# First stage of a two-layer encoder: two weight chunks loaded and split in quarters, token tiles turned half a tile ahead

**Profiler page.** How to read it: one execution, slowest core, us unless ns; L and a number is a source line. 1 busy time by engine, 2 the same in 40 slices (tenths; PEclk the granted TensorE clock), 3 DMA queues, 4 the chain that set the end, 5 groups by cost and what they waited for, 6 DMA issues and landing times.

```text
span 491.5 us, 6702 instructions; the slowest of 8 cores (489.2 to 491.5 us)
## 1 busy us (share of the span) xinstructions
PE 459.5 (93%) x2216; PEld 363.6 (74%) x2216; DVE 371.2 (76%) x370; ACT 309.9 (63%) x381; POOL 18.6 (4%) x37
## 2 busy tenths in 40 slices
PE   1799999999999999999999999999997989999984
PEld 1588888888899899897788888854466567877662
DVE  2779665755477677967999998426986879999994
ACT  3554358633433547839978877418846598989872
POOL 0006200000000000000000000000300000000001
PEclk9999999999999999999999999999996899999998
DMA  7994069422296243999999999998899999999931
GB/s 223 316 331 172 2 204 321 160 87 85 85 278 237 92 166 116 317 331 346 346 343 349 342 323 339 344 343 301 298 309 319 333 315 332 340 283 347 347 124 21
DMA packets 17953, 126.18 MB, mean 257 GB/s; under 512 B 1984, under 2 KB 2112, under 8 KB 3072
## 3 DMA queue, kind: packets, MB, share of 16 engines
q1 hardware_dynamic: 17920, 125.76, 76.7%
HBM read 125.49 MB, written 0.26 MB: 256 GB/s over the span
## 4 chain that ended last, share of the span: by engine, by line
PE 68%; issue 12%; DVE 9%; ACT 6%; DMA 3%; SPq 0%; DVEq 0%; ACTq 0%
PE ps L1304 17%; PE ps L1306 16%; PE ps L1305 16%; PE ps L1618 4%; ACT wH L527 3%; DMA xrow<-xw 3%; PE ps L1457 2%; DVE lo_more L868 2%; PE ps L1688 2%; PE ps L1413 1%; DVE wL L868 1%; PE ps L1310 1%; PE ps L1324 1%; PE ps L1311 1%; DVE rows_dve L1152 1%
## 5 line engine op out<-in xcount | busy, mean ns | idle before, releaser
L868 DVE TENSOR_TENSOR wL<-raw,wH 128x2048 fp32r<-128x2048 f32 x61 | 138.6, 2288 | 16.9 <-ACT wH L527 16.9
L527 ACT ACTIVATE wH<-raw 128x2048 fp32r<-128x2048 f32 x61 | 116.4, 1916 | 24.1 <-DMA raw<-weights 10.9
L868 DVE TENSOR_TENSOR lo_more<-raw_more,wH 128x2048 fp32r<-128x2048 f32 x41 | 93.1, 2284 | 3.7 <-ACT wH L527 3.6
L527 ACT ACTIVATE wH<-raw_more 128x2048 fp32r<-128x2048 f32 x41 | 78.2, 1916 | 7.6 <-PE ps L1306 5.3
L1304 PE MATMUL ps<-wH,hnH 128*128 128x512 f32 x96 | 38.4, 400 | 0.1
L1310 PE MATMUL ps<-wH,hf 128*128 128x512 f32 x88 | 36.0, 409 | 2.2 <-DVE lo_more L868 1.4
L1305 PE MATMUL ps<-wH,hnL 128*128 128x512 f32 x96 | 37.4, 389 | 0.0
L1304 PE MATMUL ps<-wH,hfH 128*128 128x512 f32 x88 | 35.3, 401 | 0.3 <-DVE wL L868 0.3
L1305 PE MATMUL ps<-wH,hfL 128*128 128x512 f32 x88 | 34.3, 390 | 0.0
L1306 PE MATMUL ps<-wL,hnH 128*128 128x512 f32 x84 | 32.8, 390 | 0.0
L1618 PE MATMUL ps<-raw,hn 128*128 128x512 f32 x72 | 32.1, 595 | 0.0
(11 more groups left out here) (287 smaller groups left out, 960.0 us busy)
## 6 DMA issues: line engine op xcount, KB each, us to landing
raw<-weights SPq DMA_DIRECT2D x72, 1024.0 KB, 11.1
raw_more<-weights SPq DMA_DIRECT2D x42, 1024.0 KB, 13.0
bias_rows<-rows SPq DMA_DIRECT2D x2, 1024.0 KB, 18.3
xrow<-xw SPq DMA_DIRECT2D x3, 512.0 KB, 14.2
mrow<-mem SPq DMA_DIRECT2D x1, 1024.0 KB, 22.6
x<-xw SPq DMA_DIRECT2D x1, 512.0 KB, 4.1
fin_row<-rows SPq DMA_DIRECT2D x1, 512.0 KB, 16.1
out<-res SPq DMA_DIRECT2D x1, 256.0 KB, 2.9
```

What stands on the lines that cost most here:

```text
L527: A(wH[:, i % HI, :], raw_slots[SLOT[n]], ACT.Copy).then_inc(hi_ready, 1)
L868: V.tensor_tensor(lo_slots[SLOT[n]], raw_slots[SLOT[n]], wH[:, i % HI, :].bitcast(F32), ALU.subtract).then_inc(lo_ready, 1)
```

**Starting point.**

| what | us |
|---|---|
| time before, median of 3 runs | 493.22 |
| the profiled execution: its own time | 493.05 |
| the profiled execution: span of the slowest core (core 6) | 491.5 |
| spans of the 8 cores | 489.2 to 491.5 |
| TensorE busy with products | 459.5 (93%) |
| VectorE busy | 371.2 (76%) |
| ScalarE busy | 309.9 (63%) |
| mean rate of DMA | 257 GB/s |

**Reference program.**

```python
def rmsnorm(x, g):
    xf = x.astype(F32)
    y = xf * lax.rsqrt(jnp.mean(xf * xf, axis=-1, keepdims=True) + EPS)
    return (y * g.astype(F32)).astype(x.dtype)
...
hn = rmsnorm(x, norm_mix_g[layer])
proj = hn @ a_w_in[j] + a_b_in[j]
m_out = hgrn2_mixer(proj[..., :-X_WIDTH], lb_all[layer], a_onorm_g[j])
    # q, fz, i, g = split(h, 4);  v = i
```

**Patch.** The first two chunks are each loaded by four transfers of 128 x 512 elements with a semaphore for each, and ScalarE and VectorE split them quarter by quarter. The constants (`cst`) are issued after the first two quarters, and the order of the memory rows and the bias rows is swapped. Token tile 1 is scaled on ScalarE instead of VectorE. TensorE turns tile 1 within the second half of tile 0's products, and tiles 2 and 3 between the two halves of the tile before, each half starting on its own low part. The rest of the diff counts semaphores without the first two chunks.

```diff
 sp.dma_start(x[:, :], xw[0]).then_inc(in_x, 16)
+fetch_quarter(0, 0)
+fetch_quarter(0, 1)
 sp.dma_start(cst[:, :], cst_in).then_inc(in_cst, 16)
-fetch(0)
+fetch_quarter(0, 2)
+fetch_quarter(0, 3)
 prior(1)
-fetch(1)
+for b in range(4):
+    fetch_quarter(1, b)
 prior(2)
 prior(3)
 for n in range(2, NCH):
     if n == 4:
+        sp.dma_start(bias_rows[:, :], ...).then_inc(in_rows, 16)
         sp.dma_start(mrow[:, :, :], ...).then_inc(in_mem, 16)
-        sp.dma_start(bias_rows[:, :], ...).then_inc(in_rows, 16)
...
# ScalarE
+def hi_quarter(n, b):
+    w = slice(b * BLK, (b + 1) * BLK)
+    act.wait_ge(quarter_in[n][b], 16)
+    A(wH[:, n, w], raw_slots[SLOT[n]][:, w], ACT.Copy).then_inc(quarter_hi, 1)
...
 square(0)
+hi_quarter(0, 0)
 root(0)
-hi(0)
+for b in range(1, 4):
+    hi_quarter(0, b)
 norm_hi(0)
 square(1)
-hi(1)
+hi_quarter(1, 0)
 root(1)
+act.wait_ge(n_root, 2)
+A(scaled(1), source(1), ACT.Copy, scale=sm(RT, 1)).then_inc(n_scaled1, 1)
+for b in range(1, 4):
+    hi_quarter(1, b)
 square(2)
+norm_hi(1)
 root(2)
-norm_hi(1)
 square(3)
...
# VectorE
+def lo_quarter(n, b):
+    w = slice(b * BLK, (b + 1) * BLK)
+    dve.wait_ge(quarter_hi, 4 * n + b + 1)
+    V.tensor_tensor(lo_slots[SLOT[n]][:, w], raw_slots[SLOT[n]][:, w], wH[:, n, w].bitcast(F32), ALU.subtract).then_inc(quarter_lo, 1)
...
 mean(0)
 scale(0)
+lo_quarter(0, 0)
+lo_quarter(0, 1)
 dve.wait_ge(in_cst, 16)
 norm_gain(0)
 norm_lo(0, (0,))
-lo(0)
+lo_quarter(0, 2)
+lo_quarter(0, 3)
 norm_lo(0, (1,))
 mean(1)
-scale(1)
-lo(1)
+for b in range(4):
+    lo_quarter(1, b)
+norm_gain(1)
 mean(2)
-norm_gain(1)
+norm_lo(1)
 scale(2)
-norm_lo(1)
...
# TensorE, first_rows(c)
 pe.wait_ge(n_hi, c + 1)
-pe.wait_ge(hi_ready, PLACE[n] + 1)
 for k in ks:
+    pe.wait_ge(quarter_hi, k + 1)
     mm(ps[:, 0, :], hnH[:, 0, k, :], part(n, k % 4)[0], start=(k == 0), stop=False)
 pe.wait_ge(n_lo, c + 1)
 for k in ks:
     mm(ps[:, 0, :], hnL[:, 0, k, :], part(n, k % 4)[0], start=False, stop=False)
+if c == 1:
+    turn(1)
 for k in ks:
-    ready(n, k % 4)
+    pe.wait_ge(quarter_lo, k + 1)
     ins = mm(ps[:, 0, :], hnH[:, 0, k, :], part(n, k % 4)[1], start=False, stop=(k == KT - 1))
...
 turn(0)
 first_rows(0)
-turn(1)
 first_rows(1)
-turn(2)
 for t in range(1, TILES):
-    pe.wait_ge(n_lo, 2 * t + 2)
     for c in range(2):
+        pe.wait_ge(n_lo, 2 * t + c + 1)
         value_rows(0, t, c)
-    if t < 2:
-        turn(t + 2)
+        if c == 0 and t < TILES - 1:
+            turn(t + 1)
```

More of the change, by code:

```diff
@@ L103, with landings, splits @@
 AHEAD = 3
+QUARTERED = 2
+def landings(n):
+    return 16 * (HELD[n] - (SLOT[n] < QUARTERED))
+def splits(n):
+    return PLACE[n] + 1 - QUARTERED
 COL, NCOL = {}, 0
@@ L263, in build @@
         hi_ready, lo_ready, chunk_done = sem("hi_ready"), sem("lo_ready"), sem("chunk_done")
+        quarter_in = [[sem(f"quarter_in{n}_{b}") for b in range(4)] for n in range(QUARTERED)]
+        quarter_hi, quarter_lo = sem("quarter_hi"), sem("quarter_lo")
         in_cst, in_x, in_mem, in_rows, in_rows1, in_fin, stored = (sem(n) for n in (
@@ L268, in build @@
         consts, pool_own, dve_own = sem("consts"), sem("pool_own"), sem("dve_own")
-        n_sq, n_ms, n_root, n_scaled, n_tr, n_gain, n_hi, n_lo = (sem("n_" + n) for n in (
-            "sq", "ms", "root", "scaled", "tr", "gain", "hi", "lo"))
+        n_sq, n_ms, n_root, n_scaled, n_scaled1, n_tr, n_gain, n_hi, n_lo = (sem("n_" + n) for n in (
+            "sq", "ms", "root", "scaled", "scaled1", "tr", "gain", "hi", "lo"))
         lb_shift, lb_exp, lb_done = sem("lb_shift"), sem("lb_exp"), sem("lb_done")
@@ L428, in fetch, with fetch_quarter @@
                 sp.dma_start(raw_slots[SLOT[n]], weights[STORE[n]]).then_inc(landed[SLOT[n]], 16)
-            sp.dma_start(x[:, :], xw[0]).then_inc(in_x, 16)
-            sp.dma_start(cst[:, :], cst_in).then_inc(in_cst, 16)
             def prior(t):
                 sp.dma_start(xrow[:, t - 1, :], xw[t]).then_inc(in_prior[t - 1], 16)
-            fetch(0)
+            def fetch_quarter(n, b):
+                w = slice(b * BLK, (b + 1) * BLK)
+                sp.dma_start(raw_slots[SLOT[n]][:, w], weights[STORE[n], :, w]).then_inc(quarter_in[n][b], 16)
+            sp.dma_start(x[:, :], xw[0]).then_inc(in_x, 16)
+            fetch_quarter(0, 0)
+            fetch_quarter(0, 1)
+            sp.dma_start(cst[:, :], cst_in).then_inc(in_cst, 16)
+            fetch_quarter(0, 2)
+            fetch_quarter(0, 3)
             prior(1)
-            fetch(1)
+            for b in range(4):
+                fetch_quarter(1, b)
             prior(2)
@@ L441, in _ @@
                 if n == 4:
+                    sp.dma_start(bias_rows[:, :], rows_in[0:1, 0:2 * D].partition_broadcast(P)[:, 0, :]).then_inc(in_rows, 16)
                     sp.dma_start(mrow[:, :, :], mem.rearrange("t p d -> p t d")).then_inc(in_mem, 16)
-                    sp.dma_start(bias_rows[:, :], rows_in[0:1, 0:2 * D].partition_broadcast(P)[:, 0, :]).then_inc(in_rows, 16)
                 if n == FIRST["gu0"] + 4:
@@ L505, in _ @@
             pool.wait_ge(consts, 1)
-            pool.wait_ge(lo_ready, PLACE[FIRST["i"] + 3] + 1)
+            pool.wait_ge(lo_ready, splits(FIRST["i"] + 3))
             levels_masks()
@@ L523, in hi @@
                 i = PLACE[n]
-                act.wait_ge(landed[SLOT[n]], 16 * HELD[n])
+                act.wait_ge(landed[SLOT[n]], landings(n))
                 if i >= HI:
@@ L866, in lo @@
                 i = PLACE[n]
-                dve.wait_ge(hi_ready, i + 1)
+                dve.wait_ge(hi_ready, splits(n))
                 V.tensor_tensor(lo_slots[SLOT[n]], raw_slots[SLOT[n]], wH[:, i % HI, :].bitcast(F32), ALU.subtract).then_inc(lo_ready, 1)
+            def lo_quarter(n, b):
+                w = slice(b * BLK, (b + 1) * BLK)
+                dve.wait_ge(quarter_hi, 4 * n + b + 1)
+                V.tensor_tensor(lo_slots[SLOT[n]][:, w], raw_slots[SLOT[n]][:, w], wH[:, n, w].bitcast(F32), ALU.subtract).then_inc(quarter_lo, 1)
             def ahead(n):
@@ L1299, in ready @@
                 if b == 0:
-                    pe.wait_ge(lo_ready, PLACE[n] + 1)
+                    pe.wait_ge(lo_ready, splits(n))
             def exact(to, a, b, start, stop):
@@ L1313, in turn @@
             def turn(u):
-                if u < FFN0:
-                    pe.wait_ge(n_scaled, u + 1)
+                if u == 1:
+                    pe.wait_ge(n_scaled1, 1)
+                elif u < FFN0:
+                    pe.wait_ge(n_scaled, u + 1 - (u > 1))
                 for half in range(2):
@@ L1613, in whole_rows @@
             def whole_rows(n, c, bank, first=0, last=4):
-                pe.wait_ge(landed[SLOT[n]], 16 * HELD[n])
+                pe.wait_ge(landed[SLOT[n]], landings(n))
                 for kk in range(first, last):
```

**Predicted.** TensorE's dense run, busy all but 0.24 us from 25 to 210 us, was taken to set the time. Starting it 3.4 us earlier, less 1.1 for tile 2's turn, saves 2.3: 493.2 - 2.3 = 490.9 us, range 489.6 to 492.9.

**Outcome.** Run time stayed within half a per cent, up by 0.46%.

The changed kernel takes 496.24 us in the median of 5 runs, the kernel before beside it 493.31: it is slower, with a ratio of 1.0046, 95% interval 1.0032 to 1.0059 (2.3 us). The median counts one disturbed run of 548.69 us, with one die at a lower clock, that the ratio leaves out; the middle of the other four is 495.67. The profiled execution took 496.24 us with a span of 494.7 on its slowest core, which is now core 7; the spans of the 8 cores go from 491.3 to 494.7.

The account below looks back on a forecast made before the run.

Parts of the forecast that it names:

- With quarters most of that split falls into the wait.: ScalarE at the start: chunk 0's split falls into its 3.43 us transfer wait; tile 0's split starts near 11.1, not 12.49.
- The dense run at 22.0 instead of 25.37, less tile 2's turn: 2.3 us.: TensorE's dense products start 3.4 us earlier; tile 2's turn, about 1.1 us, moves inside the run; 2.3 us saved.
- What comes later starts from its progress.: From 25 to 210 us TensorE is busy all but 0.24 us, so later work follows its progress.
- That a shift there reaches the end: The time falls by the dense run's earlier start; DMA, full from 210 to 320 us, should move with TensorE.
- The way to a slower kernel that was named, short rows on full queues that make chunk 1 and tiles 1 and 2 land 3.3 us late (494.2),: Start transfers: quarter-length rows on full queues delay chunk 1, tiles 1 and 2 about 3.3 us; 494.2 us; slower chance 0.10.

**Why the prediction was wrong.**

Forecast were 490.9 us (489.6 to 492.9), by a dense run of products that starts 2.3 us earlier. Measured were 496.24 us and a ratio of 1.0046 (1.0032 to 1.0059), 2.3 us slower. The loss has two separate causes, and each was taken away by an edit of its own.

- A first quarter that lands late, and with it tile 0. A quarter of a chunk is read as rows of 2 KB at steps of 8 KB. With the quarters laid out together in memory alone, the ratio fell to 1.0027 (1.0010 to 1.0044).
- A new wait. TensorE waits 1.18 us on every core for VectorE ahead of the transposes of the second memory tile (the kernel's second input, 256 rows, is normalised and turned in two such tiles at about 48 and 55 us). With the lower bounds, a softmax of a small table that holds VectorE from 49.7 to 53.8 us on core 6, moved behind these tiles alone, the wait was gone and the ratio fell to 1.0016 (1.0004 to 1.0029). The same move in the kernel before changed nothing (1.0000, 0.9987 to 1.0014).

With both edits it was 0.9984 (0.9970 to 0.9997). Which cause is the larger is not shown: by the ratios the edits saved 0.9 and 1.5 us, with intervals that overlap, and by the traces they brought the second memory tile forward by 1.57 and 1.41 us (means of the 8 cores). From the forecast gain of 2.3 us to the loss of 2.15 us of span it is 4.45 us: 2.73 of them lie ahead of the first memory tile, 1.33 between the two memory tiles, and 0.39 behind.

- *"With quarters most of that split falls into the wait."* ScalarE was to split the quarters of chunk 0 while the rest still landed, so that tile 0's own split would start near 11.1 us and the first row products near 11.7. This is the first step that failed. It took for granted that the quarters land evenly over the time that the whole chunk had taken, and it put the cost to tile 0 of standing behind them at nothing. ScalarE took up the first quarter at 8.97 us on the mean of the cores, and the whole chunk at 10.78 before; DMA moved 63 GB/s from 4 to 8 us on core 6, with its engines 0.87 busy, where it had moved 240. Chunk 0's split ended only at 12.21 on that core. Moreover, tile 0's root stands behind the first quarter in ScalarE's list and its gain behind the low parts of two quarters in VectorE's. Tile 0 was scaled at 9.80 instead of 7.20, its split on core 6 began at 12.71, behind a wait for VectorE's gain, and the first row products began at 13.83 (mean) instead of 13.46. With the quarters together in memory the quarter came at 6.75 and the products at 12.26. With the root alone moved ahead of the quarter, the ratio was 1.0042 (1.0027 to 1.0056), so ScalarE's order alone is not the cause. Chunk 1 was no later than forecast: on no core did ScalarE wait for its last three quarters. But ScalarE came to them late and was done with them at 19.38 on core 6, where 17.6 was forecast.
- *The dense run at 22.0 instead of 25.37, less tile 2's turn: 2.3 us.* It began at 24.29 (mean), and 24.73 before; with tile 2's transposes (1.03 us on core 6) still to come, TensorE was 0.43 us behind at the first memory tile. On core 6 tile 1, which was to be turned by 20.0, was turned from 20.76 on, and the dense run began at 24.00, behind a wait of 1.27 us for tile 1's low part. The size of the gain was also read from one core. Core 6 was late in the profile before: its dense run began at 25.37, 0.64 later than the mean. With both losses away the first memory tile was turned 1.07 us earlier than before (46.44 to 47.51), so that 1.1 us, not 2.3, is what the reordering gave at this place, with tile 0's root and gain still behind the quarters.
- *"What comes later starts from its progress."* TensorE's start was to set the time of all that follows, since it has next to no idle time from 25 to 210 us. This is the second step that failed: no idle time says nothing of how near the others are behind it. Tile 2 is now turned after 12 dense products instead of ahead of them (26.82 on core 6 instead of 24.28, with a dense run that began 1.37 earlier), and its gain, its split, chunk 2 and all that follows in VectorE's list slipped with it. VectorE waits 1.05 to 1.09 us for those transposes on each core, and took up chunk 2 2.18 us later than before; TensorE was only 0.43 late, so VectorE lost 1.75 us against it. The slack was smaller. The gain of the first memory tile frees the bank for the second tile's transposes. In the changed kernel, where TensorE waits for it, the transposes follow 0.83 us behind the start of that gain; in the kernel before they followed 1.25 us behind it (means of the 8 cores), so that 0.42 us were to spare. 1.75 - 0.42 = 1.33, and by 1.33 the way from the first memory tile to the second grew, 1.18 of it as a wait.
- *That a shift there reaches the end* was right. From the second memory tile to the end of the span it took 436.8 us before and 437.2 after (means), and a step of 1.4 us at that tile came out as 1.5 us of time when the lower bounds were moved.
- *The way to a slower kernel that was named, short rows on full queues that make chunk 1 and tiles 1 and 2 land 3.3 us late (494.2),* had the direction and part of the mechanism. But it was the first quarter of chunk 0 that landed late and not chunk 1, and the step between the rows that did it: rows of the same length side by side moved 214 GB/s in the same stretch.

The Trainium skill bears on the transfers in "Perfetto Trace Analysis", section DMA Optimizations. It says that going from 2 KB to 4 or 8 KB can improve the rate dramatically. Here rows of 2 KB side by side moved 214 GB/s and rows of 8 KB 240 GB/s from 4 to 8 us on core 6, so that the length made little difference. It also says that splitting transfers may let some of them start sooner, and that the whole may end sooner if the DMA engines are generally idle. Here they were nearly full (0.84 to 0.96 busy from 4 to 8 us on the 8 cores), and the first quarter came only 1.8 us ahead of where the whole chunk had come (8.97 to 10.78).

Three things stay open. The last 0.39 us of span, behind the second memory tile, lie within what this stretch differs by from kernel to kernel (means of 436.8 to 437.6 us), and no run was aimed at them. Tile 2's turn put back ahead of the dense run, with nothing else undone, was not tried, so that it made VectorE late is read from the traces: VectorE waits for that turn on every core, and it takes up chunk 2 between 7.88 and 7.92 us behind the start of the dense run both in the changed kernel and with the quarters together in memory, against 5.26 to 5.28 before. So the late first quarter is not what made it late. The other parts of the change (the constants behind two quarters, the order of memory and bias rows, tile 1 scaled on ScalarE) were not undone one by one.

**What to carry to other kernels.**

An engine that is never idle may still have one close behind it: before moving work between two engines' lists, read in the trace by how much each hand-over further on is early (here 0.42 us), because that slack is all that may slip for nothing. When a transfer is split so that its first part comes early, lay that part out together in memory (here 1.57 us at the second memory tile). Keep work that does not need it ahead of it in every list: moved in ScalarE's list alone it gave nothing clear of noise here, since VectorE's list held the same tile. Take the size of a gain at the start of a kernel from all cores, not from the slowest one alone.

**What the runs showed of the hardware.**

- A quarter of a chunk read as 128 rows of 2 KB at steps of 8 KB was slow at first: from 4 to 8 us the 8 cores moved 63 to 193 GB/s, 101 on the mean, with engines 0.84 to 0.96 busy. The same bytes side by side moved 203 to 248, 219 on the mean, and whole rows of 8 KB 225 to 246, 236 on the mean. From 8 to 10 us, when the later quarters with the same step followed, core 6 moved 371 GB/s, so the step is not slow at all times. Why the first reads are slow was not tried.
- The start scatters over the cores by more than the whole change: in one profile of the changed kernel the first quarter came at 6.94 us on core 0 and at 9.80 on core 7.
